# Gate products of the recurrent blocks in three rounded parts, later in their chunk

**Profiler page.** One profiled execution on the slowest core, in us unless ns is written; L12 is line 12 of the kernel. 1 busy time (PEld: TensorE's weight loads), 2 busy tenths in 40 slices (PEclk: granted clock), 3 DMA queues, 4 the chain that ended last, 5 costly groups with the idle time before them and its releaser, 6 DMA issues.

```text
span 889.1 us, 12410 instructions
## 1 busy us (share of the span) xinstructions
PE 843.2 (95%) x5013; PEld 557.9 (63%) x5013; DVE 401.1 (45%) x602; ACT 277.0 (31%) x447; POOL 46.4 (5%) x81
## 2 busy tenths in 40 slices
PE   7999999998999999999999999999999999898983
PEld 7999999998999988887543444434444333233331
DVE  6965555565887755546132222322223212321216
ACT  6444444445777744442210111101111011001103
POOL 4000000001322400000000000000000000000000
PEclk9999999998999999999999999999999999999997
DMA  9555555574666378656899999999999999999992
GB/s 252 150 143 142 142 145 144 149 185 125 181 169 179 125 291 341 236 203 273 337 401 422 422 420 421 419 421 421 422 421 422 420 422 421 421 421 421 422 403 110
DMA packets 127216, 266.42 MB, mean 300 GB/s; under 512 B 9555, under 2 KB 93620, under 8 KB 102324
## 3 DMA queue, kind: packets, MB, share of 16 engines
q1 hardware_dynamic: 126994, 265.76, 79.7%
q10 hardware_dynamic: 178, 0.05, 0.0%
HBM read 263.69 MB, written 2.10 MB: 299 GB/s over the span
## 4 chain that ended last, share of the span: by engine, by line
PE 75%; DMA 20%; DVE 3%; ACT 1%; issue 0%; POOL 0%; SPq 0%; DVEq 0%; ACTq 0%
PE ps L1688 18%; DMA w_slot<-in_exp_w_up 15%; PE ps L1401 9%; PE ps L1406 9%; PE ps L1402 9%; PE ps L1705 8%; PE ps L1579 7%; PE ps L1586 3%; PE ps L1715 3%; DMA w_slot<-in_exp_w_down 3%; PE ps L1661 2%; DMA raw<-in_w_in 2%; PE ps L1482 1%; PE ps L1384 1%; PE ps L1651 1%; PE ps L1480 1%
## 5 line engine op out<-in xcount | busy, mean ns | idle before, releaser
L1688 PE MATMUL ps<-w_slot,x_t 128*64 128x512 f32 x1024 | 240.3, 600 | 12.0 <-DMA w_slot<-in_exp_w_up 11.9
L1401 PE MATMUL ps<-xt_hi,w_hi 128*128 128x272 f32 (+1 forms) x640 | 165.2, 292 | 2.7 <-DVE xt_lo L914 2.7
L1688 PEld LDWEIGHTS ps<-w_slot,x_t 128*64 128x64 f32 x1024 | 77.0, 136 | 138.2 <-issue 137.5
L1402 PE MATMUL ps<-xt_lo,w_hi 128*128 128x272 f32 (+1 forms) x640 | 161.1, 286 | 0.0
L901 DVE TENSOR_TENSOR w_lo<-raw,w_hi 128x2048 fp32r<-128x2048 f32 x56 | 127.8, 2286 | 43.4 <-ACT w_hi L644 43.4
L1228 DVE SCALAR_TENSOR_TENSOR h_res<-ps,gates,h_res 128x1024 f32<-128x1024 f32 x64 | 81.8, 1283 | 143.1 <-PE ps L1715 143.1
L644 ACT ACTIVATE w_hi<-raw 128x2048 fp32r<-128x2048 f32 x56 | 107.2, 1919 | 91.1 <-DMA raw<-in_w_in 52.1
L1401 PEld LDWEIGHTS ps<-xt_hi,w_hi 128*128 128x128 f32 x640 | 121.5, 190 | 6.6 <-issue 4.0
L1705 PE MATMUL ps<-w_slot,h_f 128*64 128x512 f32 x504 | 113.4, 597 | 9.0 <-DVE h_f L1237 8.1
L1402 PEld LDWEIGHTS ps<-xt_lo,w_hi 128*128 128x128 f32 x640 | 121.5, 190 | 0.3
L826 ACT ACTIVATE gu_sb<-ps,tok 128x512 f32<-128x512 f32 x16 | 11.0, 690 | 250.3 <-PE ps L1688 250.3
(11 more groups left out here) (244 smaller groups left out, 775.3 us busy)
## 6 DMA issues: line engine op xcount, KB each, us to landing
w_slot<-in_exp_w_gate SPq DMA_DIRECT2D x64, 1024.0 KB, 21.9
w_slot<-in_exp_w_up SPq DMA_DIRECT2D x64, 1024.0 KB, 23.4
w_slot<-in_exp_w_down SPq DMA_DIRECT2D x64, 1024.0 KB, 23.5
raw<-in_w_in SPq DMA_DIRECT2D x40, 1024.0 KB, 5.7
raw<-in_w_out SPq DMA_DIRECT2D x16, 1024.0 KB, 5.0
h_res<-in_x SPq DMA_DIRECT2D x2, 1024.0 KB, 6.8
out<-yout SPq DMA_DIRECT2D x4, 512.0 KB, 3.9
g_w<-in_gate_a_w SPq DMA_DIRECT2D x8, 64.0 KB, 1.9
```

The costliest lines, as they stand in the source:

```text
L1401: eng.matmul(o, w_hi[s][:, k, :], act_hi[:, k, t0:], start=(k == 0), stop=False, skip_group_check=True)
L1402: eng.matmul(o, w_hi[s][:, k, :], act_lo[:, k, t0:], start=False, stop=False, skip_group_check=True)
L1688: ins = eng.matmul(ps[side * C:(side + 1) * C, bank, :], x(2 * j + c), w_slot[slots[side]][:, half, c * F:(c + 1) * F], start=(j + c == 0) ...
```

**Old kernel.**

- time, median of 3 runs: 889.48 us (888.69 to 891.58)
- the profiled execution, own time: 890.67 us
- its span: 889.1 us
- PE busy: 843.2 us (95%), 5013 matmuls
- DVE busy: 401.1 us (45%)
- ACT busy: 277.0 us (31%)
- mean granted TensorE clock: 0.988

**Reference program.**

```python
xc = conv_b + sum(conv_w[k] * shifted(u, k))              # causal, 4 taps
xh = xc.reshape(B, T, 8, 128)
r = sigmoid(einsum('btgi,gij->btgj', xh, wa) + ba)
i = sigmoid(einsum('btgi,gij->btgj', xh, wx) + bx)
log_a = -8 * r * softplus(-lru_a_param)
a, b = exp(log_a), sqrt(-expm1(2 * log_a)) * (i * xc)
h = scan(h_t = a_t * h_(t-1) + b_t) ; lru_out = h * gelu(yg)
```

**Modification.** The gate weights and xc are each split into a rounded part (ScalarE) and a rest (VectorE), and each gate is the sum of three products of rounded operands. The rounding of the gate weights stands ahead of the copy of u on ScalarE, that of xc behind the rounding of chunk n + 3; on VectorE the rest of the gate weights stands ahead of the convolution, that of xc behind the w_lo of chunk n + 2. The gates move from ahead of hi pair 14 to ahead of lo product 12 of the second chunk. xc_hi and xc_lo take the place of s_sb, a buffer of the attention heads. In a branch for overfull experts, semaphores are shared by pairs of slots.

```diff
+        S_AT = WREG + 4 * (2 * KC * T + TX + 2 * T + NT * P + P)
+        xc_hi, _, XC_LO = place("xc_hi", [P, T], F32R, S_AT)
+        xc_lo = place("xc_lo", [P, T], F32R, XC_LO)[0]
...
-        extra_in = [sem(f"extra_in{i}") for i in range(PAIRS)]
+        extra_in = [sem(f"extra_in{i}") for i in range(PAIRS // 2)]
...
@@ ScalarE, lru
                 split(0)
                 if not peeled:
                     mix_lru(g - 2)
+                eng.wait_ge(gates_in[b], 32 * (i + 1))
+                at_least(eng, gates_done, g)
+                eng.activation(g_hi[:, :, :], g_w[:, b, :, :], ACT.Copy).then_inc(g_hi_ready, 1)
                 eng.wait_ge(chunk_done, n + 1)
                 at_least(eng, xc_ready, g)
                 eng.activation(u_pad[:, CONVW - 1:], ps[:, 0, 0:T], ACT.Copy).then_inc(acc_out, 1)
...
                 split(1)
+                eng.wait_ge(xc_ready, g + 1)
+                eng.activation(xc_hi[:, :], xc[:, :], ACT.Copy).then_inc(xc_hi_ready, 1)
 
                 eng.wait_ge(gates_done, g + 1)
@@ VectorE, lru
+                def gate_rest():
+                    eng.wait_ge(g_hi_ready, g + 1)
+                    at_least(eng, gates_done, g)
+                    eng.tensor_tensor(g_lo[:, :, :], g_w[:, b, :, :], g_hi[:, :, :].bitcast(F32), ALU.subtract)\
+                       .then_inc(g_lo_ready, 1)
+
+                def xc_rest():
+                    eng.wait_ge(xc_hi_ready, g + 1)
+                    eng.tensor_tensor(xc_lo[:, :], xc[:, :], xc_hi[:, :].bitcast(F32), ALU.subtract).then_inc(xc_lo_ready, 1)
+
+                gate_rest()
                 eng.wait_ge(acc_out, n + 1)
                 for k in range(CONVW):
...
                 else:
                     lo(n + 2, (s + 2) % RING)
+                xc_rest()
                 if not peeled:
                     mix_lru_low(g - 2)
                 lo(n + 3, (s + 3) % RING)
@@ TensorE
             def gates(g, b, i):
-                eng.wait_ge(xc_ready, g + 1)
-                eng.wait_ge(gates_in[b], 32 * (i + 1))
+                eng.wait_ge(g_lo_ready, g + 1)
+                eng.wait_ge(xc_lo_ready, g + 1)
                 at_least(eng, th_ri_ready, 2 * g)
                 if is0(i) and b == 0:
                     eng.wait_ge(biased, HEADS)
-                eng.matmul(ps[:, 3, 0:T], g_w[:, b, 0, :], xc[:, :], start=True, stop=True)
-                eng.matmul(ps[:, 4, 0:T], g_w[:, b, 1, :], xc[:, :], start=True, stop=True).then_inc(gates_done, 1)
+                for k in range(2):
+                    o = ps[:, 3 + k, 0:T]
+                    eng.matmul(o, g_hi[:, k, :], xc_hi[:, :], start=True, stop=False)
+                    eng.matmul(o, g_hi[:, k, :], xc_lo[:, :], start=False, stop=False)
+                    ins = eng.matmul(o, g_lo[:, k, :], xc_hi[:, :], start=False, stop=True)
+                ins.then_inc(gates_done, 1)
...
                 chunk(n + 1, 2 * b + 1, 1, xt_hi, xt_lo, NM,
-                      extras=early + [(14, gates_turn_o if is0(i) and b == 1 else lambda: gates(g, b, i))])
+                      extras=early + [(KC + 12, gates_turn_o if is0(i) and b == 1 else lambda: gates(g, b, i))])
```

More of the change, by code:

```diff
@@ L201, in build @@
         (xt_hi, xt_lo, q_t, k_t, v_t, v_tm, v_meta, s_sb, a_sb, at_x, at_m, o_sb, u_pad, yg_t, xc, th_ri, a_t, tg,
-         lr1, lr2, lr3, gl1, gl2, hs_t, g_w, lru_f, junk_a) = region(
+         lr1, lr2, lr3, gl1, gl2, hs_t, g_w, lru_f, junk_a, g_hi, g_lo) = region(
             WREG, limit, ("xt_hi", [P, KC, T], F32R), ("xt_lo", [P, KC, T], F32R),
@@ L210, in build @@
             ("gl2", [P, 2, TX], F32), ("hs_t", [P, 2, T], F32), ("g_w", [P, 2, 2, P], F32), ("lru_f", [P, TX], F32),
-            ("junk_a", [P, NT, P], F32))
+            ("junk_a", [P, NT, P], F32), ("g_hi", [P, 2, P], F32R), ("g_lo", [P, 2, P], F32R))
         PHASE1_END = region_end[0]
+        S_AT = WREG + 4 * (2 * KC * T + TX + 2 * T + NT * P + P)
+        xc_hi, _, XC_LO = place("xc_hi", [P, T], F32R, S_AT)
+        xc_lo = place("xc_lo", [P, T], F32R, XC_LO)[0]
         HN_HI = STAGE + RING_BYTES * OUT_RING
@@ L312, in build @@
             sem("xc_ready"), sem("gates_done"), sem("th_ri_ready"), sem("ix_ready"), sem("at_ready"))
+        g_hi_ready, g_lo_ready, xc_hi_ready, xc_lo_ready = (sem("g_hi_ready"), sem("g_lo_ready"), sem("xc_hi_ready"),
+                                                            sem("xc_lo_ready"))
         q_ready, sqrt_ready, scanned, lru_ready = sem("q_ready"), sem("sqrt_ready"), sem("scanned"), sem("lru_ready")
@@ L508, in _ @@
                         for j in range(PAIRS):
-                            load_pair(e, j, j, extra_in[j])
+                            load_pair(e, j, j, extra_in[j // 2])
                         eng.wait_ge(X.pair_used, PAIRS * (k - NE + 1))
@@ L1739, in extras @@
                         for j in range(HID_PAIRS):
-                            eng.wait_ge(extra_in[j], 16 * (i + 1))
-                            if j % 2 == 0:
-                                eng.wait_ge(extra_in[j + 1], 16 * (i + 1))
+                            eng.wait_ge(extra_in[j // 2], 2 * 16 * (i + 1))
                             hidden(X, lambda kc: x_at(1, kc, 0), 2, j, (j - j % 2, j - j % 2 + 1))
```

**Estimate beforehand.** TensorE's products set the pace before; the change makes a ScalarE-VectorE loop of 14.6 us the bound. Waits of 14.2 us less 3.0 saved give 11 net, plus 1 for the last block: 901.5 us, range 893 to 911.

**After the run.** The kernel now needs 0.91% more time.

The changed kernel takes 898.14 us (median of 4 runs, 897.05 to 899.79) against 889.68 us (888.69 to 891.58) in the same comparison: a ratio of 1.0091, 95% interval 1.0075 to 1.0108, that is 8.5 us slower.

What follows compares the result with a forecast made beforehand.

Steps and rivals of the forecast that it cites:

- The change lengthens a loop past TensorE's block, 14.6 us against 12.4: Recurrent blocks: the path through ScalarE and VectorE from gates to next gates takes 14.6 us, TensorE's own work 12.4.
- TensorE waits 1.6 us in block 1 and 2.1 us in each of blocks 2 to 7, 14.2 us in all: At the gates, TensorE waits for the rest of xc behind w_lo: some 14.2 us, 11 us net of the saving.
- The products save 0.37 us per block, 3.0 us in all: On TensorE, six rounded products take 0.75 us where two f32 gate products took 1.12; 3.0 us saved over eight blocks.
- The last block's later finish costs 1 us more: Behind the last recurrent block: the output projection needs its output, so its later finish adds 1 us.
- A clock that falls behind each wait would add up to 10 us: TensorE, recurrent blocks: if 2 us waits lower its granted clock, up to 10 us more follow; sets the upper end.
- The later place wouldn't cover w_lo: Gates placed 16 products later still wait for w_lo on VectorE; about 1.6 us of waiting remains in block 1.

**Why the prediction was right, and where its terms were off.**

The main cause of the 8.5 us is a loop of dependences through ScalarE and VectorE that became longer than TensorE's own work in a block. It runs from the gates of one block over ScalarE's table load, tanh, exp, square root and the rounding of the next weights to the copy of u, over the convolution and the w_lo subtraction on VectorE to the rest of xc, and from there to the next gates. In the changed kernel it takes 14.54 us per block in the middle blocks, where TensorE has 12.4 us of work, so TensorE waits at the gates (1.89 us at the full clock). Three runs show it from different sides. With the rest of xc and that of the gate weights left out, the six matmuls kept, the round fell to 12.42 us and the kernel took 889.1 us instead of 898.1. With the rest of xc only moved ahead of the w_lo subtraction, nothing left out, it took 894.0. And with nothing but ScalarE's loop written out, which takes a table load of 1.28 us off the same path, it took 893.1.

- *The change lengthens a loop past TensorE's block, 14.6 us against 12.4.* Right for the looped middle blocks: 14.54 us in the trace after.
- *TensorE waits 1.6 us in block 1 and 2.1 us in each of blocks 2 to 7, 14.2 us in all.* This is the step that was mis-sized. From the end of one wait for the gates to that of the next on ScalarE, the rounds up to blocks 1 to 7 were 12.64, 13.62, 14.54, 14.68, 14.54, 14.45 and 13.18 us, together 97.65 us, or 10.9 us over seven times 12.4. The profile marks 7.4 us of that as TensorE waiting at the gates, in six blocks; 1.4 us passed at the half clock in place of waiting, and the rest has no mark. Four rounds were as forecast and three were not. The forecast took the round of one looped block for all. In the blocks that are written out ahead of and behind the loop the table load of 1.28 us stands ahead of the wait for the gates, off the path; with ScalarE's loop written out every such round from the third on was about 13.15 us. In block 1 ScalarE had no mix to round, its copy of u even waited 0.50 us for TensorE, and the round was 12.64, where a wait of 1.6 us had been forecast.
- *The products save 0.37 us per block, 3.0 us in all.* Too much, since it came from one block in which the f32 pair took 1.12 us, 0.12 of it a gap ahead of its first product; in the blocks beside it the pair takes 0.98, and the six products take 0.76 to 0.79. Both at the later place and without waits, the rounds were 12.58 us with the pair and 12.42 with the six: 0.16 us per block, 1.3 over eight. With the rests left out, so that nothing waited, the kernel was 1.2 us faster than before (ratio 0.9986, 0.9976 to 0.9995).
- *The last block's later finish costs 1 us more.* Nothing of it is seen: the last block's gates came 8.7 us later in the profiled execution, but the first output product 6.8 us and the first expert product 6.8 us, as less of TensorE's work stood behind gates at the later place. The expert stage began later by the 6.8 us and ended 6.3 us later.
- *A clock that falls behind each wait would add up to 10 us.* It fell behind one of the six waits only, and cost little there. From 249 to 252 us TensorE was busy 1.31 of 3 us, and from 252 to 255 its granted clock was 0.50 (of the two levels 1.2 and 2.4 GHz the lower one). The next wait at the gates was then 0.50 us instead of 1.89, because the loop, not TensorE, set the round: it was 14.68 us against 14.54 in its neighbours. With the gates at their old place the waits were 2.4 us, and the clock fell behind five of seven (to 0.52 in one window). TensorE was then on the loop: rounds with a fallen clock took 16.6 us and one at full clock 15.0, and the kernel took 913.2 us. The Trainium skill, page "TensorE: Matmul & The Clock Gate", section "HAM oscillation — how this bites in real kernels", describes this pattern of a wait followed by a cold stretch. These traces agree for one wait of six and for five of seven; behind the others the clock stayed at 1.00. They add that the cold stretch cost 1.5 us of a round where TensorE was on the path and 0.1 where it wasn't.
- *The later place wouldn't cover w_lo.* Right, but it did shorten the wait, from 2.4 to 1.9 us at full clock. The later place alone changed nothing (890.9 against 890.4 us, ratio 1.0006, 0.9992 to 1.002), while without it the new products took 913.2 us and with it 898.1.

In sum: the seven rounds of the kernel before were 89.18 us, 2.4 over seven times 12.4, and those after 97.65 us, 10.9 over it. The difference is 8.5 us, and 8.5 us were measured between the medians, where 14.2 - 3.0 + 1 = 12 had been forecast. Against the forecast, the lost time in the rounds was 3.3 us smaller and the 1 us for the last block absent, while 2.4 us were gained where 3.0 had been counted; part of these 2.4 were the gaps ahead of the f32 pair at the old place. That the two figures of 8.5 us are so close is partly luck, as the rounds come from one execution of each kernel and these two executions lie 6.4 us apart.

The table load took 1.28 us in every row. The Trainium skill, page "ScalarE: Activation LUTs", section "What ACT_TABLE_LOAD costs", has 1283 ns for it, and about 1380 ns of drain beside it. The load agrees; of a drain nothing is seen here. In the kernel before, the load at 265.43 us starts 0.02 us behind the end of the tanh at 265.00, and the square root starts 0.02 us behind its end:

```profile
265.00 0.41 ACT L710 ACTIVATE gl<-gl 128x256 f32<-128x256 f32 x1
265.43 1.28 ACT L760 ACT_TABLE_LOAD   x1
266.73 0.43 ACT L760 ACTIVATE lr<-lr 128x272 f32<-128x272 f32 x1
```

**What to carry to other kernels.**

Where TensorE looks saturated, write down the round of the other engines from one iteration's result to the next one's, in program order with every copy and weight preparation that stands on it; its slack is what a change may spend. Here it was small: in the middle blocks ScalarE waited 0.5 to 1.1 us ahead of the copy of u, in a round of 12.7 us. A new small operation costs what stands ahead of it in its engine's order: the rest of xc took 0.43 us, and it brought 2.3 us of w_lo onto the path. Read the round in the looped and in the written-out iterations, as they can differ: here they were 14.54 and 13.18 us.

**What the runs showed of the hardware.**

- The same source line had ScalarE's table load in another place in looped and in written-out code. In the looped blocks it starts only when the gates are done (at 281.00 us, with the wait ahead of it), in the written-out ones it is done ahead of the wait. With all blocks written out the kernel took 893.1 us instead of 898.1.
- A pair of f32 matmuls (128x128 by 128x272) cost TensorE 0.16 us more than six of rounded operands, which took 0.76 to 0.79: three rounded products were only a little cheaper than one f32 product.
- A stretch of half clock behind a wait lengthened the round from 14.54 to 14.68 us where the other engines set it. With the gates at their old place, where TensorE's products were on it, it lengthened the round from 15.0 to 16.6 us.
